# Later x tiles, bias copies on the casting queue, x scaled on GpSimd, and tanh one iteration on, in a hybrid attention layer

## The edit

An eighth x buffer is taken from BT's room. The casting queue waits for x tile 2 before slices 2 to 4 of w_ada, and w_v follows x tile 7. Tiles 8 to 15 and both copies of the bias go from SyncE's queue to GpSimd's. The scaling of x for blocks 1 to 3 goes from VectorE to GpSimd (`pool_xn`), in among its rope adds. ScalarE does the squares of block 3 earlier. Tanh of a gate, and the multiply behind it, come one iteration later.

```diff
@@ -179,7 +179,7 @@
 
 
         wab = [bf16v(o_G + i * 2048, 2048).rearrange("p (k n) -> p k n", k=8) for i in range(4)]
-        xt = [f32v(o_QB + i * 1024, 1024) for i in range(7)]
+        xt = [f32v(o_QB + i * 1024, 1024) for i in range(7)] + [f32v(o_BT + 1544, 1024)]
         NXT = len(xt)
         cosT = f32v(o_A, 2048)
         sinT = f32v(o_A + 2048, 2048)
@@ -229,6 +229,7 @@
         d_wada = [sem(f"d_wada{i}") for i in range(4)]
         d_wgate = sem("d_wgate")
         d_xt = [sem(f"d_xt{i}") for i in range(NXT)]
+        d_x2 = [sem(f"d_x2{i}") for i in range(NXT)]
         d_wk, d_wv = sem("d_wk"), sem("d_wv")
         d_wq = [sem(f"d_wq{i}") for i in range(2)]
         d_slot = [sem(f"d_slot{i}") for i in range(12)]
@@ -334,20 +335,8 @@
             e.wait_ge(d_wada[3], 16)
             for tb in range(4, NXT):
                 e.dma_start(out=xt[tb], in_=x_v[tb]).then_inc(d_xt[tb], 16)
-            e.wait_ge(s_xn, 1)
-            e.dma_start(out=xt[0], in_=x_v[NXT]).then_inc(d_xt[0], 16)
-            e.wait_ge(d_row, 16)
-            for nt in range(4):
-                for i, tiles in enumerate(((8, 9, 10, 11), (12, 13, 14), (15,))):
-                    sp_shuffle(e, 3 * nt + i, nt)
-                    for tb in (tiles if nt == 0 else ()):
-                        e.wait_ge(s_xn, tb - NXT + 1)
-                        e.dma_start(out=xt[tb % NXT], in_=x_v[tb]).then_inc(d_xt[tb % NXT], 16)
-                if nt == 1:
-                    e.dma_start(out=scr_d, in_=bass.AP(row_t, 0, [[512, 8], [0, 128], [1, 512]])).then_inc(d_scr, 16)
-                if nt == 2:
-                    e.wait_ge(d_scr, 16)
-                    e.dma_start(out=BT, in_=bass.AP(scr_t, 127, [[511, 128], [65536, 8], [1, 384]])).then_inc(d_bt, 16)
+            for r in range(12):
+                sp_shuffle(e, r, r // 3)
             e.dma_start(out=GG[0:1, :], in_=gpost_d).then_inc(d_gpost, 16)
             for n in range(NT):
                 for hb in range(2):
@@ -387,20 +376,43 @@
         def pool_program(e):
             e.dma_start(out=cbf, in_=cbf_d).then_inc(d_cbf, 16)
             for cb in range(4):
+                if cb == 1:
+                    e.wait_ge(d_xt[2], 16)
                 e.dma_start(out=wab[cb], in_=wada_v[cb]).then_inc(d_wada[cb], 16)
             e.dma_start(out=Wqkv[:, :, 0:128], in_=wk_d.rearrange("p (k n) -> p k n", k=8)).then_inc(d_wk, 16)
             for i in range(2):
                 e.dma_start(out=Wqkv[:, :, 128 + 256 * i:384 + 256 * i], in_=wq_d[i].rearrange("p (k n) -> p k n", k=8)).then_inc(d_wq[i], 16)
-            e.dma_start(out=Wqkv[:, :, 640:896], in_=wv_d.rearrange("p (k n) -> p k n", k=8)).then_inc(d_wv, 16)
             e.wait_ge(d_rope, 16)
             for tab, a0 in ((cosT, 0), (sinT, 96)):
                 e.tensor_tensor(out=tab.rearrange("p (r c) -> p r c", r=32), in0=ropec[:, a0:a0 + 32].unsqueeze(2).broadcast_to([128, 32, 64]),
                                 in1=ropec[:, a0 + 32:a0 + 96].unsqueeze(1).broadcast_to([128, 32, 64]), op=ALU.mult).then_inc(s_rtab, 1)
-            for r in range(12):
+            e.wait_ge(d_xt[7], 16)
+            e.dma_start(out=Wqkv[:, :, 640:896], in_=wv_d.rearrange("p (k n) -> p k n", k=8)).then_inc(d_wv, 16)
+            e.wait_ge(s_xn, 4)
+            for tb in range(8, 12):
+                e.dma_start(out=xt[tb - 8], in_=x_v[tb]).then_inc(d_x2[tb - 8], 16)
+            pool_rope(e, 0)
+            pool_rope(e, 1)
+            pool_xn(e, 1, (0, 1, 2, 3), 1)
+            pool_rope(e, 2)
+            e.wait_ge(s_xn, 8)
+            for tb in range(12, 16):
+                e.dma_start(out=xt[tb - 8], in_=x_v[tb]).then_inc(d_x2[tb - 8], 16)
+            pool_xn(e, 2, (0, 1, 2, 3), 2)
+            for i in range(5):
+                e.dma_start(out=wslot[7 + i], in_=wcol_v[i]).then_inc(d_slot[7 + i], 16)
+            e.wait_ge(d_row, 16)
+            e.dma_start(out=scr_d, in_=bass.AP(row_t, 0, [[512, 8], [0, 128], [1, 512]])).then_inc(d_scr, 16)
+            pool_rope(e, 3)
+            pool_xn(e, 3, (0, 1), 3)
+            pool_rope(e, 4)
+            pool_xn(e, 3, (2, 3), 4)
+            pool_rope(e, 5)
+            e.wait_ge(s_xn, 16)
+            e.wait_ge(d_scr, 16)
+            e.dma_start(out=BT, in_=bass.AP(scr_t, 127, [[511, 128], [65536, 8], [1, 384]])).then_inc(d_bt, 16)
+            for r in range(6, 12):
                 pool_rope(e, r)
-                if r == 2:
-                    for i in range(5):
-                        e.dma_start(out=wslot[7 + i], in_=wcol_v[i]).then_inc(d_slot[7 + i], 16)
             e.wait_ge(s_rmm, 12)
             e.wait_ge(s_v, 8)
             for i in range(4):
@@ -425,6 +437,14 @@
                     e.wait_ge(s_f, number[("gb", 3, 3)] + 1)
                     e.wait_ge(s_g1, 1)
                     e.dma_start(out=wgate, in_=wada_v[5]).then_inc(d_wgate, 16)
+
+        def pool_xn(e, nt, tiles, r):
+            e.wait_ge(s_radd, 2 * r + 2)
+            e.wait_ge(s_rstd, nt + 1)
+            e.wait_ge(s_T, 4 * nt)
+            for i in tiles:
+                tb = 4 * nt + i
+                e.tensor_scalar(out=xn[i], in0=xt[tb % NXT], scalar1=rstd1[:, tb:tb + 1], scalar2=1.0, op0=ALU.mult, op1=ALU.mult).then_inc(s_xn, 1)
 
         def pool_rope(e, r):
             a, b = t1[r % 2], t2[r % 2]
@@ -713,9 +733,8 @@
             act_rope_sq(e, 0)
             act_rope_sq(e, 1)
             act_rope_rq(e, 0)
-            act_x(e, 1, (0, 1))
+            act_x(e, 1, (0, 1, 2, 3))
             act_rope_sq(e, 2)
-            act_x(e, 1, (2, 3))
             act_rope_rq(e, 1)
             act_v(e, 0)
             act_v(e, 1)
@@ -724,28 +743,26 @@
             for nt in range(1, 4):
                 r = 3 * nt
                 act_rope_sq(e, r)
+                if nt == 1:
+                    act_x(e, 3, (0, 1, 2, 3))
                 act_rope_sq(e, r + 1)
                 act_rope_rq(e, r)
-                if nt == 1:
-                    act_x(e, 3, (0, 1))
                 act_rope_sq(e, r + 2)
                 act_rope_rq(e, r + 1)
                 act_v(e, 2 * nt)
-                if nt == 1:
-                    act_x(e, 3, (2, 3))
                 act_v(e, 2 * nt + 1)
                 act_rope_rq(e, r + 2)
             for i in range(len(pre_jobs)):
                 act_pre(e, i)
-            for m in range(nM + 1):
+            for m in range(nM + 2):
                 if m < nM:
                     act_a_exp(e, 2 * m)
                     act_a_exp(e, 2 * m + 1)
-                if m >= 1:
+                if 1 <= m <= nM:
                     act_b_exp(e, (m - 1) // 8, (m - 1) % 8)
-                    for k, a, b, part in work[m - 1]:
-                        if k in ("ga", "gb") and part == 1:
-                            act_tanh(e, k, a, b)
+                for k, a, b, part in (work[m - 2] if m >= 2 else ()):
+                    if k in ("ga", "gb") and part == 1:
+                        act_tanh(e, k, a, b)
             for tb in range(NT):
                 b0 = 0 if tb % 2 == 0 else 2
                 yps = psum[:, b0:b0 + 2, :]
@@ -759,7 +776,7 @@
         def act_x(e, nt, tiles):
             for i in tiles:
                 tb = 4 * nt + i
-                e.wait_ge(d_xt[tb % NXT], 16 * (tb // NXT + 1))
+                e.wait_ge(d_xt[tb] if tb < NXT else d_x2[tb - NXT], 16)
                 if tb >= 1:
                     e.wait_ge(s_sq1, tb)
                 e.activation(out=junk, in_=xt[tb % NXT], func=AF.Square, accum_out=ss1[:, tb:tb + 1]).then_inc(s_sq1, 1)
@@ -843,7 +860,9 @@
             e.tensor_tensor(out=cact_f, in0=c_sb, in1=e_sb, op=ALU.mult).then_inc(s_cact, 1)
             e.wait_ge(s_cact, 3)
             e.tensor_copy(out=cact_bf, in_=cact_f).then_inc(s_cact, 1)
-            dve_xn(e, 0)
+            e.wait_ge(s_rstd, 1)
+            for i in range(4):
+                e.tensor_scalar_mul(out=xn[i], in0=xt[i], scalar1=rstd1[:, i:i + 1]).then_inc(s_xn, 1)
             e.wait_ge(d_sink, 16)
             e.tensor_scalar(out=nsink, in0=sinkb, scalar1=-1.0, scalar2=1.0, op0=ALU.mult, op1=ALU.mult).then_inc(s_nsink, 1)
             e.wait_ge(s_brow, 1)
@@ -862,12 +881,10 @@
             dve_rope_t(e, 1, 0)
             dve_rope_out(e, 0)
             dve_rope_t(e, 2, 0)
-            dve_xn(e, 1)
             dve_hT(e, 1, (0, 1))
             dve_rope_out(e, 1)
             dve_hT(e, 1, (2, 3))
             dve_rope_out(e, 2)
-            dve_xn(e, 2)
             for nt in range(1, 4):
                 r = 3 * nt
                 dve_rope_t(e, r, nt)
@@ -879,8 +896,6 @@
                 dve_rope_out(e, r)
                 dve_rope_t(e, r + 2, nt)
                 dve_rope_out(e, r + 1)
-                if nt == 1:
-                    dve_xn(e, 3)
                 dve_rope_out(e, r + 2)
             e.wait_ge(s_rst, 12)
             e.wait_ge(d_shuf[10], 128)
@@ -906,7 +921,7 @@
                     dve_a_recip(e, G - 1, k8)
                 if G >= 1 and k8 == 4:
```

(10 more changed lines are left out.)

## The computation

```python
# per core: x (2048, 1024) f32, c (1024), weights; 8 heads A + 8 heads B of width 64, 2 kv heads each
mod = silu(c) @ w_ada + b_ada
shift, scale, gate = split(mod, 3)
h = rms_norm(x, g_pre) * (1 + scale) + shift
qa, ka, va, ga, qb, kb, vb, gb = split(h @ w_in)
qa = axial_rope(rms_norm(qa, qn_a)); ka = axial_rope(rms_norm(ka, kn_a))
oa = softmax(qa @ ka.T / 8) @ va * silu(ga)          # over all 2048 keys
s  = qb @ kb.T / 8 + rel_bias                        # keys within +-128
ob = softmax_with_sink(s) @ vb * silu(gb)
y  = concat(oa, ob) @ w_out
out = x + gate * rms_norm(y, g_post)
```

## Baseline

| | before |
|---|---|
| time, median of 3 runs | 614.87 us (614.71 to 614.96) |
| profiled execution's own time | 615.03 us |
| span of the profiled core (slowest of 8) | 613.5 us |
| spans of the other cores | 604.1 to 613.1 us |
| busy over the span: PE, ACT, DVE, POOL | 79%, 68%, 60%, 24% |
| 0 to 42 us: DMA share, GB/s | 0.97, 171 |
| 42 to 130 us: PE, DVE, ACT, POOL busy of 88 us | 62.75, 59.69, 34.79, 25.07 us |
| 130 to 168 us: PE, DVE busy of 38 us | 31.55, 16.17 us |
| 200 to 540 us: PE, ACT, DVE, POOL busy of 340 us | 301.51, 313.06, 230.56, 87.04 us |
| attention starts | about 170 us |

### Its profile

One profiled execution on the slowest core, in us unless ns is written; L12 is line 12 of the kernel. 1 busy time (PEld: TensorE's weight loads), 2 busy tenths in 40 slices (PEclk: granted clock), 3 DMA queues, 4 the chain that ended last, 5 costly groups with the idle time before them and its releaser, 6 DMA issues.

```text
span 613.5 us, 10590 instructions; the slowest of 8 cores (604.1 to 613.5 us)
## 1 busy us (share of the span) xinstructions
PE 483.9 (79%) x3014; PEld 192.7 (31%) x3014; DVE 366.5 (60%) x728; ACT 418.0 (68%) x736; POOL 145.9 (24%) x96
## 2 busy tenths in 40 slices
PE   0108459786979988988988988988988987887994
PEld 0005235343423333333333333333333332332441
DVE  0014747867115766666766666766666766675675
ACT  0030555242378999989999989999999889952432
POOL 4400703433401122122222132122132224220000
PEclk9997788797989999999999999999999999998998
DMA  8997392144711112112313112213116367848785
GB/s 111 185 211 182 102 239 64 44 159 128 138 24 27 27 27 53 27 27 40 56 26 52 28 27 36 44 26 53 27 28 112 66 98 70 112 80 280 273 306 211
DMA packets 72243, 58.69 MB, mean 96 GB/s; under 512 B 54602, under 2 KB 61514, under 8 KB 71420
## 3 DMA queue, kind: packets, MB, share of 16 engines
q1 hardware_dynamic: 63996, 44.29, 28.4%
q0 software_dynamic: 8192, 13.73, 15.3%
HBM read 48.12 MB, written 10.50 MB: 96 GB/s over the span
## 4 chain that ended last, share of the span: by engine, by line
PE 53%; ACT 13%; DVE 12%; DMA 10%; issue 9%; SPq 1%; POOL 0%; DVEq 0%; POOLq 0%; ACTq 0%
PE psum L651 11%; ACT big L810 9%; PE psum L617 8%; PE psum L603 8%; PE psum L703 7%; DMA big<-x 7%; PE psum L619 6%; PE psum L549 4%; DMA big<-big 3%; PE psum L679 2%; DVE big L934 2%; PE psum L585 2%; DVE big L981 2%; DVE big L1035 2%; DVE big L980 1%
## 5 line engine op out<-in xcount | busy, mean ns | idle before, releaser
L810 ACT ACTIVATE big<-psum 128x1024 bf16<-128x1024 f32 x256 | 247.1, 1020 | 8.4 <-PE psum L604 7.3
L451 POOL TENSOR_TENSOR big<-big 128x1536 bf16<-128x1536 f32 (+1 forms) x32 | 84.4, 2638 | 251.3 <-DVE big L1049 251.3
L1035 DVE CUSTOM_DVE_ANT_0 big<-psum,big 128x384 f32<-128x384 f32 (+1 forms) x128 | 75.9, 593 | 77.6 <-PE psum L679 76.6
L603 PE MATMUL psum<-big 64*128 64x512 bf16 x256 | 84.0, 379 | 37.6 <-ACT big L810 35.9
L617 PE MATMUL psum<-big 128*64 128x512 bf16 x256 | 100.2, 391 | 4.8 <-DVE big L981 3.9
L618 PE MATMUL psum<-big 128*64 128x512 bf16 x256 | 100.7, 393 | 0.0
L620 PE MATMUL psum<-big 128*64 128x512 bf16 x256 | 97.6, 381 | 0.0
L619 PE MATMUL psum<-big 128*64 128x512 bf16 x256 | 97.5, 381 | 0.0
L651 PE MATMUL psum<-big 128*128 128x512 bf16 x352 | 91.6, 383 | 0.0
L604 PE MATMUL psum<-big 64*128 64x512 bf16 x256 | 85.3, 385 | 0.0
L824 ACT ACTIVATE big<-big 128x384 f32<-128x384 f32 (+1 forms) x128 | 77.5, 606 | 5.3 <-DVE big L1035 4.7
(11 more groups left out here) (110 smaller groups left out, 668.9 us busy)
## 6 DMA issues: line engine op xcount, KB each, us to landing
big<-x SPq DMA_DIRECT2D x32, 512.0 KB, 6.4
out<-big SPq DMA_DIRECT2D x16, 512.0 KB, 3.6
big<-w_ada POOLq DMA_DIRECT2D x6, 1024.0 KB, 15.9
big<-w_col POOLq DMA_DIRECT2D x13, 256.0 KB, 9.8
big<-big SPq DMA_DIRECT2D x80, 32.0 KB, 2.9
scr<-row SPq DMA_DIRECT2D x1, 2048.0 KB
big<-w_out POOLq DMA_DIRECT2D x8, 256.0 KB, 6.1
big<-scr SPq DMA_DIRECT2D x1, 1536.0 KB, 8.9
```

Of the source, the lines that this page charges most:

```text
L451: e.tensor_tensor(out=P4[hb][:, :, jsl], in0=s4[hb][:, :, jsl], in1=den[:, i0:i0 + 4].unsqueeze(2).broadcast_to([128, 4, 128 * (c1 - c0)]) ...
L603: e.matmul(bank(sL), QKA[lo, 4, ksl], QKA[lo, hp, qsl], start=True, stop=True)
L810: e.activation(out=PT[i % 4], in_=psum[:, sL:sL + 2, :], func=AF.Exp, scale=0.125).then_inc(s_exp, 1)
L1035: e.tensor_tensor_reduce(out=s4[hb][:, h % 4, jsl], in0=bank(7)[:, 0:128 * (c1 - c0)], in1=BT[:, h, jsl], scale=-0.125, scalar=nsink[:, h: ...
```

## Expected

The prediction took ScalarE's exponentials to bound attention, and waits for x tiles and a shuffle to delay the start. Its terms, -7 -6 -2 -9 = -24 us, gave 591 us; with 2 us for GpSimd's queue 593 us, range 582 to 606.

## On the chip

New time over old: 0.963, so faster.

The kernel takes 591.94 us (588.99 to 596.97, 4 runs) where the kernel before takes 614.91 us on the same chip (4 runs): a ratio of 0.963, 95% interval 0.956 to 0.970, or 23 us less. The forecast was 593 us, and the range of 582 to 606 us holds it. By stages the sum is another one than the forecast's.

| | before | after | difference | forecast |
|---|---|---|---|---|
| first hT | 53.5 | 46.2 | -7.3 | -7 |
| first hT to first exponential | 116.1 | 114.7 | -1.4 | -8 |
| first exponential to first output matmul | 370.9 | 355.8 | -15.1 | -9 |
| from there to the end | 68.4 | 69.3 | +0.9 | 0 |

A forecast was written before the change was run, and what follows sets the result against it.

The forecast's parts named there:

- the term for the attention stage: Attention stage: tanh an iteration later ends ScalarE's 18.5 us wait, TensorE's own load gives back half: -9 us.
- the term for the middle of the first stage: First hT to first exponential: shuffles freed from the bias copy, -6 us, and x scaling off VectorE, -2 us.
- the 2 us allowed for GpSimd's longer queue: GpSimd's queue: an allowance of 2 us for its added work, raising the forecast from 591 to 593 us.
- The start: Kernel start: x tiles 0 to 2 ahead let adaLN work fall inside w_ada's load; first hT some 7 us earlier.
- The way to slower: First stage and attention: GpSimd delays rope adds 6 to 8 us per block, TensorE bounds attention: 618 us; slower 0.07.
- The scaling of x on GpSimd: First stage: scaling leaves VectorE for GpSimd, at an estimated 1.8 us a tile ahead of rope adds: -2 us in all.

## Review

### Why the prediction was right, and where two of its terms were wrong

The prediction said 614.9 - 24 + 2 = 593 us, and the kernel took 591.94 us. The sign and the main mechanism were right. That the time came out within 1 us was luck: the term for the attention stage was 6.1 us too small and the term for the middle of the first stage 6.6 us too large (4.6 us, if the 2 us allowed for GpSimd's longer queue are counted to it), and they cancelled.

**The main cause of the gain is tanh, one iteration later.** ScalarE, which bounds the attention stage, ran tanh in the iteration whose gate matmuls and eviction had only just been issued: the trace of before has 18.5 us of idle time ahead of 32 tanh, all of it ended by VectorE's eviction, and the trace of after has none. This was isolated in a form of the kernel in which one kind of DMA, a transposing one of the attention stage, is a plain copy: there the kernel before takes 614.2 us, with the tanh part alone 598.3 us, and with the whole change 590.4 us, so tanh makes 15.9 of 23.7 us. The attention stage shortened by 15.1 us with the tanh part alone there, and by 15.1 us in the kernel itself with the whole change. I forecast -9 us, on the argument that TensorE's load in iterations with gate matmuls gives back half of 18.5 us. That step failed. Of ScalarE's idle time 4.7 us came back ahead of the exponentials (8.4 to 13.1 us over the stage) and 1.0 us ahead of branch B's (5.3 to 6.3 us). A row of the trace before points the same way: TensorE's score matmuls waited 34.3 us for exponentials in the stage, and this wait fell to 20.6 us. So TensorE made up for its own load mostly out of time in which it had waited for ScalarE; that reading fits the rows, and no run tests it by itself.

**The start: right.** By sending x tiles 0 to 2 ahead of most of w_ada I put the first hT 7 us earlier, and it came 7.3 us earlier in the median of the cores (53.5 to 46.2 us). The x tiles no longer end the wait there, w_ada's last slice does, and only its quarter of the adaLN matmuls is left behind it.

**The middle of the first stage: wrong, -8 us forecast (-6 for the shuffles, -2 for the scaling of x) and -1.4 us measured** (116.1 to 114.7 us from the first hT to the first exponential). Three steps:

- I took the chain's 7.47 us wait for a shuffle to come from the bias's scratch copy standing ahead on the same queue, and forecast -6 us for another queue. The copy went to GpSimd's queue and earlier, to 94.6 us, and there a chain piece of 6.57 us waits for the shuffles of block 1, with the copy in flight. What slowed these shuffles was the copy's traffic of 2 MB: with one head written instead of eight they landed in 1.8 to 1.9 us instead of 2.3 to 7.4 us, VectorE's wait of 2.6 to 5.5 us on all cores was gone, and attention started 2.8 us earlier. The trace of before could have told that order was not the whole of it: the four shuffles of block 1, issued before the copy, landed in 1.8 to 1.9 us, and of those of block 2, issued 8 us behind it, the first two landed in 3.2 us, while 151 to 222 GB/s still flowed to 137 us, and the others in 7.0 and 7.5 us. That fits a copy that shares the DMA engines, and not one that holds back what stands behind it until it is done. The Trainium skill's page "DMA: Bandwidth & Descriptors", section "Issuing engines are not separate DMA queues", states that transfers issued from different engines run on the same 16 DMA engines and interleave; the trace agrees, with a wait of 6.57 us on two queues against 7.47 us on one.
- I did not price a new wait that the change puts in GpSimd's order. It waits for x tile 7 before it loads w_v, until 58.4 us, then takes 3.1 us to issue w_v and x tiles 8 to 11, and the first rope add stands behind these and starts at 62.0 us, while VectorE was through with the products at about 54 us. With the first two rounds' adds ahead of that wait, attention started 3.5 us earlier and the kernel took 588.4 us instead of 590.4 us (the intervals of the two overlap). Beside it the second slice of w_q, which now shares the engines with x tiles 4 to 7, kept TensorE waiting for 5.0 us (2.7 to 5.1 us on seven of the cores); that was not tried by itself.
- The scaling of x on GpSimd was forecast to gain 2 us, and with it back on VectorE attention started 2.0 us later and the kernel took 592.2 us instead of 590.4 us. The size fits, though the times alone leave it open.

The 3.5 and 2.8 us of the first two steps and the 1.4 us measured make 7.7 us, near the 8 us forecast; the two were not run together, so whether they add up is not shown.

**The way to slower** (GpSimd's work delaying its rope adds by 6 to 8 us in each of three blocks, and TensorE bounding attention, 618 us) did not come. Its first half came once, in block 0, by the wait for x tile 7 and not by the scaling, which takes 4.4 us for four tiles instead of the 7.2 us I estimated. Its second half is ruled out by the kernel with tanh moved alone, whose attention stage is 15.1 us shorter.

### What to carry to other kernels

Where a bounding engine idles for an operation's operand that another engine makes within the same iteration, move the consumer one iteration on. Here 15.1 of 18.5 us were gained though TensorE was 88% busy, and TensorE had 34.3 us of waits for the bounding engine; so read that wait before halving the gain. A transfer moved to another queue can slow the same small transfers as before, as the bias's copy did here (6.57 us against 7.47 us), so ask what it will now overlap. And when a wait is put into the in-order stream of an engine that also computes, look for the first work behind it and when that work would have been ready.

### What the runs showed of the hardware that was not expected

GpSimd held VectorE up, first in a place that was not on the end's path. The four scalings of block 0 on VectorE met the building of the rope tables on GpSimd; the kernel after, in order of time:

```profile
22.96 11.23 DVE L865 TENSOR_SCALAR big<-big 128x1024 bf16<-128x1024 f32 x4 [17.56 <-ACT big L788]
```

```profile
24.44 7.20 POOL L387 TENSOR_TENSOR big<-big 128x2048 f32<-128x2048 f32 x2
```

The first of the four took 9.24 us and the others 0.74 us each; on all eight cores it is so (9.24 to 9.28 us). It started at 22.96 us, while GpSimd was issuing the loads of w_q and 1.5 us before the first table operation, and ended past both of them; before the change, with GpSimd idle, the four took 2.74 us together. The table operations themselves lost nothing (3.62 us each, 3.61 us before). The Trainium skill's "GPSIMD Engine Reference", section "Key points", states that GpSimd shares its SBUF interfaces with VectorE, with contention for VectorE's instructions in a 2-port mode or with two inputs. The trace agrees that they contend; whether this instruction, which has one input, was in such a mode it does not show. That one instruction stood still through both of GpSimd's, over 7.2 us, is what I had not expected. It cost nothing here, as w_ada landed at 44.1 us.

The same shows in the attention stage, as a side effect of moving the gate's multiply (`dve_gt`, two inputs in SBUF) one iteration on. Of 31 of them none took over 0.68 us before, and none ran beside GpSimd's products of branch B. After the change eight ran beside them for 0.4 to 2.5 us; seven of these took 1.7 to 3.0 us, and all others 0.6 to 0.7 us (each on the slowest core). The mean went from 0.67 to 1.13 us, and to 1.14 us with the tanh part alone, which makes 14 of the 16.8 us by which VectorE's busy time rose. The stage still became 15.1 us shorter; whether some of the 3.4 us by which this falls short of ScalarE's 18.5 us are owed to the slower multiplies was not tried.
